# A two-layer hybrid encoder on eight cores: a new hand-written order of steps in the mixer, between the passes and in the recurrence

### Which function is being tuned?

```
def conv_pool_mixer(h, w_in, dw_w, dw_b, ln_g, ln_b, pool_w, pool_scale, w_out):
    z = h @ w_in                                     # 1024 -> 1536
    a_val, a_gate, u = z[..., :512], z[..., 512:1024], z[..., 1024:]
    a = a_val * sigmoid(a_gate)
    a = causal_depthwise_conv(a, dw_w, width=31) + dw_b
    a = silu(layernorm(a, ln_g, ln_b))
    pooled = trailing means of u over 2, 4, 8, 16 frames, one window for each group of 128 channels
    p = einsum('btgc,gcd->btgd', pooled - u, pool_w) * pool_scale
    return concat([a, p]) @ w_out

def hgrn2_mixer(h, w_in, lb, gn_g, w_out):           # 8 heads, state 128x128
    q, f_raw, i, g = split(h @ w_in, 4)
    f = lb + (1 - lb) * sigmoid(f_raw);  k = 1 - f;  b = cumsum(log f) in chunks
    o_t = sum_{s<=t} (q_t . k_s . exp(b_t - b_s)) i_s + (q_t exp(b_t)) S
    S   = exp(b_last) S + (k exp(b_last - b))^T i
    return (rmsnorm(o) * gn_g * silu(g)) @ w_out

h = x
for layer in (0, 1):
    h = h + (conv_pool_mixer, hgrn2_mixer)[layer](rmsnorm(h))
    h = h + (silu(rmsnorm(h) @ w1) * (rmsnorm(h) @ w3)) @ w2   # 1024 -> 2816 -> 1024
y = rmsnorm(h)
```

### What does the change do?

All products, sums and results stay as they are; the order of the steps, some buffers and a few loads change.

- **Mixer.** Of half 0, tiles 10 and 11 come after the convolution of half 0; of half 1, tiles 6 and 7 come right behind that convolution, 8 and 9 behind the convolution of half 1, and 10 and 11 behind its `stat`. `lna` of half 0 stands behind tiles 10 and 11 and in the first two steps of half 1's convolution. `pool_diff` of half 0 moves into its convolution's steps 1 and 3, step 2 of the other half's, and tile 9 of half 1; the four of half 1 follow the residuals of output tiles 0, 1, 3 and 5. GpSimd issues the weights of the output tiles between the calls of `means` in a new order. The output tiles sum the rows of `cat` in order. In the first pass, half 1 follows six tiles behind and not four, four convolution matrices are built ahead of the first `hn`, the scale of the pooling is put on the pool weights (`w1f` to `w1p`), the other factor is loaded as bf16 by GpSimd's queue, and `wc` comes behind `stat` 0.
- **State passes.** `states(m)` keeps pairs 1 and 2 in pairs; heads 6 and 7 follow one after the other, with `nrm` and `hn` of the next pass's half 0 among the tiles of head 6, and `sc`, `ex`, `ra` and `rb` of head 7 in the next pass's input tiles. GpSimd's squares wait each for a projection tile of pairs 1 (half 0) and 2 (half 1), and the last pair's weights are issued between them.
- **Recurrence.** `ra` of k-1 goes ahead of `rc` of k-2, and `rb` of k-1 ahead of `ex` of k.
- **After a full pass**, the last norm's `hn` of half 1 is cut into four parts of two tiles.
- **Start.** x's half 1 is loaded when half 0 has landed; the parameters follow x in ScalarE's queue.

The diff:

```diff
--- before
+++ after
@@ -300,44 +300,58 @@
...
             full = is_full(m)
+            over = {}
             if m == 0:
-                for s in range(2):
-                    for c in range(8):
-                        yield "nsq", 0, s, c
-                    if s == 0:
-                        yield "nrm", 0, "mix", 0, 0
-                        yield "hn", 0, "mix", 0, 0
-                over = [(("nrm", 0, "mix", 0, 1), ("hn", 0, "mix", 0, 1))]
+                for c in range(8):
+                    yield "nsq", 0, 0, c
+                yield "nrm", 0, "mix", 0, 0
+                for g in range(4):
+                    yield "mat", m, g
+                yield "hn", 0, "mix", 0, 0
+                for c in range(8):
+                    yield "nsq", 0, 1, c
+                lag = 6
+                over = {1: [("wcs", m)], 3: [("nrm", 0, "mix", 0, 1), ("hn", 0, "mix", 0, 1)]}
+                for i in range(10):
+                    over.setdefault(i, []).append(("mat", m, 4 + i))
             elif after_state(m):
-                over = [(), (("hn", m, "mix", 0, 1), ("ra", m - 1, 6)), (("ra", m - 1, 7),), (("rb", m - 1, 6),), (("rb", m - 1, 7),)]
+                lag = 4
+                over = {0: [("hn", m, "mix", 0, 1)], 1: [("sc", m - 1, 7)], 2: [("ex", m - 1, 7)], 3: [("ra", m - 1, 6)], 4: [("ra", m - 1, 7)],
+                        5: [("rb", m - 1, 6)], 6: [("rb", m - 1, 7)]}
             else:
-                over = [(("nrm", m - 1, "fin", 0, 1),), (), (("hn", m - 1, "fin", 0, 1),)]
-            for i in range(12):
+                lag = 4
+                over = {0: [("nrm", m - 1, "fin", 0, 1)]}
+                for i in range(4):
+                    over[2 + i] = [("hn", m - 1, "fin", 0, 1, 2 * i, 2 * i + 2)]
+            for i in range(10):
                 yield "in", m, 0, i
-                if i < len(over):
-                    yield from over[i]
-                if m == 0:
-                    if 0 < i:
-                        yield "mat", m, i - 1 + max(0, min(i - 5, 5))
-                    if i == 4:
-                        yield "wcs", m
-                    if 5 <= i < 9:
-                        yield "wc", m, i - 5
-                if i >= 4:
-                    yield "in", m, 1, i - 4
-                    if m == 0 and 5 <= i < 10:
-                        yield "mat", m, 2 * i - 5
+                yield from over.get(i, ())
+                if i >= lag:
+                    yield "in", m, 1, i - lag
+            for i in range(10 - lag, 6):
+                yield "in", m, 1, i
...
                 yield "conv", m, 0, jb
+                if m == 0 and jb < 2:
+                    yield "mat", m, 14 + jb
+            yield "in", m, 1, 6
+            yield "in", m, 1, 7
+            yield "stat", m, 0
+            if m == 0:
+                for g in range(4):
+                    yield "wc", m, g
+            for i in range(2):
+                yield "in", m, 0, 10 + i
+                yield "lna", m, 0, i
+            for jb in range(4):
+                yield "conv", m, 1, jb
+                if jb < 2:
+                    yield "lna", m, 0, 2 + jb
...
             yield "in", m, 1, 9
-            yield "stat", m, 0
-            for jb in range(4):
-                yield "conv", m, 1, jb
-                yield "lna", m, 0, jb
+            yield "stat", m, 1
...
             yield "in", m, 1, 11
-            yield "stat", m, 1
...
@@ -357,16 +371,16 @@
...
             yield "ln", m, k
+            if k:
+                yield "ra", m, k - 1
...
                 yield "rc", m, k - 2
-            if k:
-                yield "ra", m, k - 1
...
             yield "hp", m, k, 3
-            yield "ex", m, k
...
                 yield "rb", m, k - 1
+            yield "ex", m, k
...
@@ -396,36 +410,45 @@
...
             yield "ex", m, k
-        for p in range(1, 4):
+        for p in range(1, 3):
...
             yield "hp", m, x, 1
-            if p == 3:
-                yield "hp", m, x, 2
-                yield "hp", m, x, 3
...
             yield "ln", m, y
-            if p == 3:
-                yield "nrm", m + 1, "mix", 0, 0
-                yield "nrm", m + 1, "mix", 0, 1
-                yield "rb", m, x - 2
-            else:
-                yield "hp", m, x, 2
-                yield "rb", m, x - 2
-                yield "hp", m, x, 3
+            yield "hp", m, x, 2
+            yield "rb", m, x - 2
+            yield "hp", m, x, 3
...
             yield "rb", m, x - 1
-            if p == 3:
-                yield "hn", m + 1, "mix", 0, 0
...
             yield "hp", m, y, 3
+        yield "hp", m, 6, 0
+        yield "hp", m, 6, 1
+        yield "ln", m, 6
+        yield "nrm", m + 1, "mix", 0, 0
+        yield "hp", m, 6, 2
+        yield "hp", m, 6, 3
+        yield "sc", m, 6
+        yield "hn", m + 1, "mix", 0, 0
+        yield "hp", m, 7, 0
+        yield "hp", m, 7, 1
+        yield "ra", m, 4
+        yield "ra", m, 5
+        yield "ln", m, 7
+        yield "ex", m, 6
+        yield "hp", m, 7, 2
+        yield "hp", m, 7, 3
+        yield "nrm", m + 1, "mix", 0, 1
+        yield "rb", m, 4
+        yield "rb", m, 5
...
@@ -607,7 +630,7 @@
...
                 else:
-                    b, rows = bank("o", m, "mix", l, s, mo), range(8) if l else (4, 5, 0, 1, 2, 3, 6, 7) if s else (4, 5, 6, 7, 0, 1, 2, 3)
+                    b, rows = bank("o", m, "mix", l, s, mo), range(8)
...
@@ -795,9 +817,9 @@
...
             elif kind == "wcs":
-                w.wait_ge(wpo_in, "pool")
+                w.wait_ge(wp_in, "pool")
                 for g in range(4):
-                    act.activation(wpob[:, g, :], wpo[:, g, :], AF.Identity, scale=PSC[:, g:g + 1]).then_inc(wc_s.h, wc_s.mark(g))
+                    act.activation(w1p[:, g, :], w1f[:, g, :], AF.Identity, scale=PSC[:, g:g + 1]).then_inc(wc_s.h, wc_s.mark(g))
...
@@ -968,13 +992,13 @@
...
             if kind == "hn":
-                nk, l, s = step
+                nk, l, s, *part = step
...
                 g0 = GAIN[nk, l]
-                for c in range(8):
+                for c in range(*part or (8,)):
...
@@ -987,12 +1011,12 @@
...
                 s, i = step
-                if (s, i) == (0, 0):
-                    if m == 0:
-                        bounds()
+                if (s, i) == (0, 0) and m == 0:
+                    bounds()
+                if (s, i) == (0, 8):
                     av_halo(m, 0)
-                if s and 5 <= i < 8:
-                    pool_diff(m, 0, i - 5)
+                if (s, i) == (1, 9):
+                    pool_diff(m, 0, 3)
...
@@ -1024,10 +1048,10 @@
...
                 dve.tensor_copy(cvb[:, s, js, 0:nq], cv[:, s, js, 0:nq]).then_inc(cv_bf.h, cv_bf.mark(m, s, jb))
-                if (s, jb) == (0, 1):
-                    pool_diff(m, 0, 3)
-                if s and jb % 2:
-                    pool_diff(m, 1, jb // 2)
+                if s == 0 and jb % 2:
+                    pool_diff(m, 0, jb // 2)
+                if (s, jb) == (1, 2):
+                    pool_diff(m, 0, 2)
...
@@ -1054,8 +1078,8 @@
...
                 dve.tensor_tensor(hT[:, s, mo, 0:n], hT[:, s, mo, 0:n], ps[:, banks.of["o", m, of, l, s, mo], 0:n], ALU.add).then_inc(res.h, res.mark(m, of, l, s, mo))
-                if kind == "out" and (l, s) == (0, 0) and mo in (0, 4):
-                    pool_diff(m, 1, 2 + mo // 4)
+                if kind == "out" and (l, s) == (0, 0) and mo in (0, 1, 3, 5):
+                    pool_diff(m, 1, (mo + 1) // 2)
...
@@ -1243,18 +1266,39 @@
...
+        def squares(m, s):
+
+            n, k = size(m), 2 + 2 * s
+            for c, (b, t) in enumerate(((0, 0), (0, 1), (1, 0), (1, 1), (0, 2), (0, 3), (1, 2), (1, 3))):
+                w.wait_ge(h_mm, m - 1, k + b, t)
+                w.wait_ge(*x_landed(m, s, c))
+                pool.tensor_tensor(sqn[:, s, c, 0:n], hT[:, s, c, 0:n], hT[:, s, c, 0:n], ALU.mult).then_inc(n_sqp.h, n_sqp.mark(m, "mix", 0, s, c))
+
...
                     w.wait_ge(x_in[3], 0, 0, 3)
-            for g in range(4):
-                means(m, 0, g)
-            for mo in range(4):
-                w_out(m, 0, mo)
-            for g in range(4):
-                means(m, 1, g)
-                w_out(m, 0, 4 + g)
+            if m == 0:
+                pool.dma_start(out=wpo.rearrange("p g c -> p (g c)"), in_=wpo_d).then_inc(wpo_in.h, wpo_in.mark("pool", by=16))
+            means(m, 0, 0)
+            means(m, 0, 1)
+            if m:
+                for mo in range(4):
+                    w_out(m, 0, mo)
+            means(m, 0, 2)
+            means(m, 0, 3)
+            if m == 0:
+                for mo in range(4):
+                    w_out(m, 0, mo)
+            means(m, 1, 0)
+            w_out(m, 0, 4)
+            w_out(m, 0, 5)
+            means(m, 1, 1)
+            w_out(m, 0, 6)
+            w_out(m, 0, 7)
+            means(m, 1, 2)
+            means(m, 1, 3)
...
@@ -1273,14 +1317,12 @@
...
```

(20 more changed lines are left out.)

28 lines of the change are left out of this document (12 added, 16 removed).

### What does the profiler show before the change?

One profiled execution on the slowest core, in us unless ns is written; L12 is line 12 of the kernel. 1 busy time (PEld: TensorE's weight loads), 2 busy tenths in 40 slices (PEclk: granted clock), 3 DMA queues, 4 the chain that ended last, 5 costly groups with the idle time before them and its releaser, 6 DMA issues.

```text
span 2359.0 us, 42909 instructions; the slowest of 8 cores (2265.6 to 2359.0 us)
## 1 busy us (share of the span) xinstructions
PE 2091.4 (89%) x15304; PEld 1309.5 (56%) x15304; DVE 928.7 (39%) x1668; ACT 824.6 (35%) x1572; POOL 550.6 (23%) x972
## 2 busy tenths in 40 slices
PE   4889999888999998799998699988899868977897
PEld 1534444645444456456565456565565546866686
DVE  3751114645311166432165422276522333246522
ACT  3341112635211164421173521177412233237421
POOL 1631100325110122522134311122221142212220
PEclk9999999999999999899999899999999979999999
DMA  6535534533554464267564466534565757855694
GB/s 157 162 58 87 82 67 105 162 52 61 84 74 85 85 170 65 56 105 114 96 185 74 77 99 115 85 55 72 111 101 101 175 131 115 149 95 91 106 164 98
DMA packets 155268, 243.53 MB, mean 103 GB/s; under 512 B 57648, under 2 KB 76208, under 8 KB 152368
## 3 DMA queue, kind: packets, MB, share of 16 engines
q0 software_dynamic: 87312, 181.05, 47.3%
q1 hardware_dynamic: 67056, 58.55, 8.1%
q10 hardware_dynamic: 688, 1.11, 0.2%
HBM read 397.01 MB, written 11.01 MB: 173 GB/s over the span
## 4 chain that ended last, share of the span: by engine, by line
PE 66%; DVE 11%; issue 6%; SPq 6%; DMA 5%; ACT 4%; POOL 2%; DVEq 0%; ACTq 0%; POOLq 0%
PE ps L519 57%; DVE hn L987 4%; PE ps L613 4%; SPq L1356 4%; DMA w<-ffn_w 3%; PE ps L547 2%; DVE Eb L1081 1%; DMA hT<-xt 1%; DMA cat<-cvb 1%; DVE kt L1108 1%; PE ps L574 1%; SPq L1319 1%; SPq L1292 1%; DVE Lb L1097 1%; ACT L795 0%
## 5 line engine op out<-in xcount | busy, mean ns | idle before, releaser
L519 PE MATMUL ps<-hn,w 128*128 128x384 bf16 (+2 forms) x7040 | 1202.7, 330 | 75.7 <-DVE hn L987 33.3
L519 PEld LDWEIGHTS ps<-hn,w 128*128 128x128 bf16 x7040 | 689.3, 99 | 564.3 <-issue 124.4
L1180 POOL DMA_DIRECT2D w<-ffn_w x364 | 192.4, 530 | 1070.1 <-PE ps L519 909.7
L519 PE MATMUL ps<-h,w 128*128 128x384 bf16 (+2 forms) x2464 | 408.4, 328 | 18.2 <-DMA w<-ffn_w 17.4
L1064 DVE TENSOR_TENSOR h<-ps,tmp 128x384 bf16<-128x384 f32 (+2 forms) x308 | 171.3, 558 | 617.9 <-PE ps L519 586.1
L818 ACT ACTIVATE tmp<-ps 128x384 f32<-128x384 f32 (+2 forms) x308 | 150.1, 490 | 623.8 <-PE ps L519 622.4
L519 PEld LDWEIGHTS ps<-h,w 128*128 128x128 bf16 x2464 | 241.6, 98 | 182.2 <-issue 22.9
L733 ACT ACTIVATE sq<-hT 128x384 bf16<-128x384 f32 (+2 forms) x240 | 122.3, 527 | 532.2 <-DVE hT L1056 515.8
L1056 DVE TENSOR_TENSOR hT<-hT,ps 128x384 f32<-128x384 f32 (+2 forms) x224 | 120.0, 553 | 420.2 <-PE ps L519 311.3
L987 DVE SCALAR_TENSOR_TENSOR hn<-hT,par_sb,rstd 128x384 bf16<-128x384 f32 (+2 forms) x256 | 174.8, 790 | 76.1 <-ACT rstd L728 76.0
L613 PE MATMUL ps<-cat,w 128*128 128x512 bf16 (+2 forms) x640 | 138.1, 375 | 64.8 <-DMA cat<-cvb 58.4
(11 more groups left out here) (137 smaller groups left out, 1470.4 us busy)
## 6 DMA issues: line engine op xcount, KB each, us to landing
w<-ffn_w POOLq DMA_DIRECT2D x308, 256.0 KB, 4.8
w<-ffn_w POOLq DMA_DIRECT2D x56, 704.0 KB, 8.6
w<-hg_in POOLq DMA_DIRECT2D x112, 256.0 KB, 8.0
cmat<-conv_matrices SPq DMA_DIRECT2D x16, 1152.0 KB, 18.4
w<-w_in POOLq DMA_DIRECT2D x60, 256.0 KB, 5.3
hT<-xt SPq DMA_DIRECT2D x14, 512.0 KB, 8.8
hT<-xt SPq DMA_DIRECT2D x16, 384.0 KB, 5.2
w<-w_out POOLq DMA_DIRECT2D x40, 128.0 KB, 3.2
```

The costliest lines, as they stand in the source:

```text
L519: ins = pe.matmul(out, lhs(k), rhs(k), start=k == 0, stop=k == nk - 1)
L1180: pool.dma_start(out=arr[:, i].rearrange("p k c -> p (k c)"), in_=src).then_inc(landed[i].h, landed[i].mark(*key, by=16))
```

### How fast was the old version?

| what | value |
|---|---|
| median of three runs | 2365.52 us (2357.98 to 2369.39) |
| the profiled execution | 2360.59 us, span of its slowest core 2359.0 us |
| slowest core of the profile | core 5, an odd one |
| busy share of the span: PE, PEld | 89%, 56% |
| busy share: DVE, ACT, POOL | 39%, 35%, 23% |
| matmuls (PE instructions) | 15304 |

### What was predicted before the run?

The slowest odd cores set the time, with TensorE busy 89% and gains coming from its idling or low clock. 2360.6 - 1.5 (start) - 9.5 (mixers) - 28 (closings) - 25 (recurrences) = 2296.6, taken as 2296; range 2268 to 2334.

### What happened to the run time?

The kernel now needs 2.4% less time.

The changed kernel takes 2309.17 us in the median of four runs, against 2363.96 for the kernel before: a ratio of 0.9758, 95% interval 0.9735 to 0.9781, 2.4% less time. Forecast were 2296, that is 2.9% less, in a range of 2268 to 2334. All ratios, and the medians further down, leave out disturbed executions, in which the cores of one die took longer at a lower granted clock (without the one among these four the changed kernel's median is 2307.74); where only two others were left, both times are given.

The account below looks back on a forecast made before the run.

Parts of the forecast that it names:

- The start: Start of the kernel: reordered loads and four early input tiles win 1.5 us, between 6 lost and 8 won.
- x's half 1 now waits for half 0: Start: second block's load is issued only when the first has landed; tiles needing it come no earlier.
- the 36: Start, sign of being wrong: the first `hn` starts after 36 us.
- the four terms: Whole kernel: 1.5 us won at the start, 9.5 in mixers, 28 in closings, 25 in recurrences.
- The mixers: Five mixers: 22 us won by moved input tiles, 12.5 lost in the second half; 9.5 won together.
- The chain was said to keep its length: Mixers: statistics through normalisation to 16 moves stays as long, so four further input tiles, 5.2 us, are hidden whole.
- paid back: Mixers' second half: pooling differences behind output tiles and `means` delay half 1's normalisation, 2.5 us each, 12.5 lost.
- The closings: Ends of three state passes: 13 us from pacing squares, 18.5 from the new tail, less 3 for slowed scans: 28 won.
- The wait for head 7's keys: Closings: TensorE asks for `kt` of head pair 7 after input tile 4, waiting 2 to 4 us in each.
- The recurrences: Two full passes: waits shrink by 22.7 us for `St` and 2 for `kTt`; 25 won, bounds 10 and 36.
- The slower rival: Mixers: VectorE operations shut out for whole runs of `means`, 90 us over the sum, 2386; chance 0.03.
- The pooling rival: Mixers: every difference waits a whole `means`, stretched by half, holding half 1 longer; 5 us each, 2321; chance 0.12.

### Why the prediction came out as it did

The direction, the order of size and the largest terms held; the start and S0's mixer didn't. By its own terms, forecast against the mean of the odd cores:

- **The start**, 1.5 won: 2.7 lost. The step "x's half 1 now waits for half 0" took the wait at its word. It watches one of two queues; on core 3 that cost some 12 us, the first `hn` started at 39.6, past the 36 that the prediction had named as a sign of being wrong, and on the other three cores the start won 0.9. On core 5 alone the four terms are 3.5, 11.8, 26.8 and 23.9, near those of the sum, and its span came out; that no late load fell on core 5 is luck. The time was 11 above the sum (2307.74 in the profiled execution against 2296.6): cores 1 and 7, which gained less, end some 5 us after core 5, and core 3 another 6 after them.
- **The mixers**, 9.5 won: 6.0 won, in another distribution. From the convolution to the end of the first output tile 23.1 were won, forecast 22; but S1 to F4 won 25.8 instead of 19, and S0 lost 2.6 instead of winning 3. What failed in S0: the products and their copies were seen to enter the chain, but not that the next tile waits for their banks, nor that the combined weights come back by DRAM. What failed in the others is the reason given. The chain was said to keep its length and the tiles to be hidden whole; it became shorter, and 11.6 hang on the four tiles, in the order as it is now. Behind the first output tile 15.1 were paid back, forecast 12.5: 3.5 in S0, 4.6 in S1, 3.0, 2.5 and 1.4 in the smaller ones, through the queue on VectorE as well as through the means. Another 2.1 were lost ahead of F4's convolution, where `av_halo`, now at input tile 8, is queued behind values that wait for SyncE's moves (5.1 in the list); the prediction didn't follow that move.
- **The closings**, 28 won: 29.7. 20.6 in S0 and 9.1 in the two others, forecast 21.5 and 10 less 3 shared. Taking out the pacing loses 12, of which 9.9 lie in the closings, and the tail 13. The wait for head 7's keys is there, about as long as forecast.
- **The recurrences**, 25 won: 22.4, by another make-up. TensorE's wait for the state fell by 18.0, not 22.7, and that for the transposed keys by 9.9, not 2. The state step ahead of the keys carries the gain; without the other edit TensorE waits 8.5 us more for the keys and 4.4 less for the state, the recurrences take as long, and the 2 us for that edit don't exist.
- **The slower rival**, a VectorE operation shut out for a run of `means`, has no row: the longest normalisation in S1 is 1.39. The port costs single operations there, no runs.
- **The pooling rival** (2321) happened in its mechanism, but at little more than the forecast's own price (15.1 for 12.5, not 25 beside it).

### What carries over to other kernels?

An order written by hand moves waits along the queue of an in-order engine: for each step moved, look at what is queued behind the operation that it waits for, on every engine and DMA queue. A sum made on the slowest core's profile forecasts that core; when near equals exist, the next one sets the time, so sum the mean and keep the spread. Edits to one recurrence interact: here one gained nothing with its partner and lost 20 us without it.

### What did the runs show of the hardware?

An operation of VectorE with two SBUF operands lost the whole run of eight or sixteen squares of GpSimd though it began first: 9.24 us and 17.2 for 1.2 of work. With TensorE waiting for the state in seven heads, up to 2.7 us in F3's recurrence and up to 2.3 in F4's, the granted clock of these stretches was 0.96 and 0.93, against 0.98 in the changed kernel, so that the waits cost more than their length; in the kernel before, waits of up to 2.1 and 1.7 us stood beside 0.99 and 0.98. Two pairs of loads of 512 KB, issued by two queues within about a microsecond of each other, were there by 16.2 and 32.4 us on one core, the second pair with 3.5 MB of other loads beside it from 16.2 on.
